# Where the rows of an expert lie in its block: one after the other, or eight partitions apart

## The chip, the cores and the metric

The kernel runs on one core of one Trainium2 chip. The metric is the device time of one execution in microseconds (us), the median of several runs. The core has a matrix engine (TensorE, PE in the profile), three engines for other arithmetic (VectorE: DVE, ScalarE: ACT, GpSimd: POOL), a fifth engine, SyncE (SP), that here only issues transfers, and sixteen DMA engines that move data between the device memory and the core's own memory of 128 partitions. Each engine works through its own list of instructions in order; semaphores tie the lists together.

## The reference

One layer of a streaming encoder is computed for 512 prompt tokens and 8 x 16 sample tokens, 640 in all, in float32: a mixer (a state-space scan beside band attention), cross-attention into 256 memory tokens, and a mixture of experts. Only the last bears on the change:

```python
lg = xt @ router_g_w + router_g_b            # 4 expert groups
g_idx = top_k(lg, 1)
le = einsum('td,gde->tge', xt, router_e_w) + router_e_b
top_v, top_i = top_k(le[tok, g_idx], 2)      # 2 of the 8 experts of that group
w_sel = softmax(lg)[g_idx] * softmax(top_v)
for e in range(32):                          # gates: w_sel at the two chosen, 0 elsewhere
    h = silu(xt @ wg[e]) * (xt @ wu[e])      # 1024 -> 256
    acc += gates[:, e] * (h @ wd[e])         # 256 -> 1024
```

Each of the 640 tokens chooses two of 32 experts, so 1,280 rows are to be computed. Each expert has 3 MB of weights (gate and up together 2 MB, down 1 MB).

## The kernel before

**Blocks.** The experts are computed in 17 blocks of 128 rows (`BLOCKS`, ROWS = 128). A block is divided into parts of equal size, one for each of its experts: experts 0 to 3 have 64 rows each in blocks 0 and 1, expert 4 has block 2. The other 27 experts are sorted by how many rows chose them: the five largest have a block of 128 to themselves (blocks 3 to 7), the next fourteen have parts of 64, two to a block (blocks 8 to 14), and the eight smallest parts of 32, four to a block (blocks 15 and 16). What does not fit goes to overflow blocks behind these; with the inputs here there are none. The blocks are computed in the order `TURN`: 0, 1, 2, 8, 3, 9, 10, 11, 4, 5, 12, 13, 6, 14, 15, 7, 16. The position in this order is called *place* below, from 0 to 16.

**Rows.** The router's part on VectorE gives every token's rank among those that chose the same expert. Before the change, the i-th token of an expert lies in the i-th row of its part, so that the part's rows are filled from the first on, and the rest of the part stays unused. From ranks and parts two tables are built (`tok_idx`, `out_idx`): for each block and row, the token to read and the place to write. A table is a product on TensorE of one-hots (`slot_hot`: which row; `unit_fix` and `unit_tok`: which block, times the token's number). For the fixed experts 0 to 4 the one-hots come early (L2525) and the product is `first_tables` (L619, within the first block); for the other blocks they come from `other_rows` (L2556 to L2582), which VectorE runs behind the first block, and the product is `rest_of_tables` (L627), which TensorE runs behind the gate and up product of place 1 and before the transposes for place 2. VectorE then writes the tables (`other_tables`, L2587 to L2590).

**Moving rows.** For places 1 to 16 an indirect DMA on POOL (`rows_in`, L1838) gathers the block's rows from the device memory (`xn_scratch`), one token of 1,024 floats (4,096 bytes) to a partition; for places 0 to 15 another (`rows_out`, L1843) scatters the results to `moe_scratch`. A row that is not used has an index out of range, and nothing is moved for it. The gather for place k + 2 and the scatter for place k are issued by turns, as the block goes through. The gather for place 3 is the first that needs the second table. For place 0 the rows are brought in by TensorE instead, with one-hots (`first_hot`, L2444, used at L1264), and for place 16 the results are added by TensorE with one-hots (`last_hot`).

**One block on TensorE** (`moe_tensor`): gate and up products (`GU`, L551: eight pieces of the depth, for each half 256 columns, one matmul per part), the transposes for the next block (`TX`, L545), the transposes of the hidden rows (`HT_`, L557), the down product (`DN`, L563).

**Weights.** SP issues them (`moe_loads`): a ring of five buffers for gate/up and five for down. A load of an expert's gate/up (L527) is issued when TensorE has done the gate and up products of a block and with that freed its buffers; the down load (L531) after the down product. The place-14 and place-16 blocks hold four experts each and need four loads.

Of the kernel before, what the change touches and what calls it, by code (L numbers as in the profile page):

```python
# [18 lines left out]
ALU = mybir.AluOpType  # L19
# [3 lines left out]
P = 128  # L23
# [3 lines left out]
NT = (TP + TS) // P  # L27
# [17 lines left out]
NE = NG * EPG  # L45
# [3 lines left out]
ROWS = 128  # L49
HALF = 64  # L50
FIXED = 5
BIG0, NBIG = 4, 6
RING = 5
FEW0 = 24
QUARTER = 32
BLOCKS = ([(0, 1), (2, 3)] + [(e,) for e in range(BIG0, BIG0 + NBIG)]
          + [(e, e + 1) for e in range(BIG0 + NBIG, FEW0, 2)]
          + [tuple(range(e, e + 4)) for e in range(FEW0, NE, 4)])
TURN = [0, 1, 2, 8, 3, 9, 10, 11, 4, 5, 12, 13, 6, 14, 15, 7, 16]
PLACES = [e for b in TURN for e in BLOCKS[b]]  # L60
NB_MAIN = len(BLOCKS)
NPAST = -(-(T - HALF) // ROWS)
# [8 lines left out]
ROUND = 12582912.0  # L71
# [140 lines left out]
def program(nc, x_t, x_rows, mem_t, mem_rows, dense_w, exp_gu, exp_dn, ck_t, cv, cmk_t, cmv, cols, k_gain, mk_gain,  # L212
# [3 lines left out]
    with ctx:  # L216
# [12 lines left out]
        def at(off, *dims, p0=0, p1=P):  # L229
            n = int(np.prod(dims))  # L230
            v = arena[p0:p1, off:off + n]
            if len(dims) == 1:
                return v
            names = "abcd"[:len(dims)]
            s = " ".join(names)
            return v.rearrange(f"p ({s}) -> p {s}", **{k: d for k, d in zip(names, dims)})

        def sem(name):
            return ctx.enter_context(nc.semaphore(name))

        def spread(ap, shape):

            return ap.to_broadcast(shape)
# [13 lines left out]
        def const(*dims):  # L257
            off = pos[0]
            pos[0] += int(np.prod(dims))
            assert pos[0] <= R  # L260
            return at(off, *dims)
# [22 lines left out]
        iota_slot = const(ROWS)  # L284
# [109 lines left out]
        def rt(*dims):  # L394
            off = rpos[0]
            rpos[0] += int(np.prod(dims))
            assert rpos[0] <= R + 14592
            return at(off, *dims)
# [15 lines left out]
        first_hot = [rel_ext[:, P * i:P * i + P] for i in range(3)] + [bias_new[:, 0:P], bias_s[:, 0:P]]  # L414
        first_w = d_tmp[:, 0:2 * NT].rearrange("p (t e) -> p t e", t=NT)
# [16 lines left out]
        S = {n: sem(n) for n in names}  # L432
# [16 lines left out]
        def done(eng, key):  # L449

            eng.wait_ge(product_ready, PRODUCED[key])
# [13 lines left out]

        row_f, blk_f, slot_f, v2s = (rt(2, NT) for _ in range(4))
        w12 = rt(2, NT)
        rank_sb = rt(NT + 1, NE)
        key_mul, key_add, key, place, base, cap_e, far, few = (rt(NE) for _ in range(8))
        extra, incl, ovb = rt(NE), rt(NE), rt(NE)  # L470
# [4 lines left out]
        slot_hot = [at(o, 2, NT, ROWS) for o in (QT + 6144, R + 23808)]  # L475
# [4 lines left out]
        slot_fix = at(R + 25238, 2, NT)  # L480
# [10 lines left out]
        def first_place(k):  # L491

            return sum(len(BLOCKS[b]) for b in TURN[:k])

        def columns(k):

            experts = BLOCKS[TURN[k]]
            n = ROWS // len(experts)
            return [(first_place(k) + i, n * i, n) for i in range(len(experts))]
# [3 lines left out]
        def moe_loads(sp):  # L503
# [17 lines left out]
            for k in range(NB_MAIN):  # L521
                following = [n + RING for n, _, _ in columns(k) if n + RING < NE]
                experts = [sp.value_load(place_expert[0:1, PLACES[n]:PLACES[n] + 1], min_val=0, max_val=NE - 1) for n in following]
                if following:
# [1180 lines left out]
        def _(pool):  # L1705
# [127 lines left out]
            def rows_in(k):  # L1833
                if k >= 2:
                    pool.wait_ge(moe["tx_done"], 2 * k - 2)
                if k == NFIX:
                    pool.wait_ge(drained["tab"], 2)
                g.indirect_dma_start(xg[k % 2], None, xn_dram.ap(), bass.IndirectOffsetOnAxis(tok_idx[:, TURN[k]:TURN[k] + 1], 0),  # L1838
                                     bounds_check=T - 1, oob_is_err=False).then_inc(moe[f"xg{k % 2}"], 16)

            def rows_out(k):
                pool.wait_ge(moe["ye_ready"], 2 * k + 2)
                g.indirect_dma_start(moe_dram.ap(), bass.IndirectOffsetOnAxis(out_idx[:, TURN[k]:TURN[k] + 1], 0), ye[k % 2], None,  # L1843
                                     bounds_check=2 * T - 1, oob_is_err=False).then_inc(moe[f"y_st{k % 2}"], 16)
# [31 lines left out]
        def _(dve):  # L1876
            n_chain = [0]
            v = nc.vector

            def link(ins):  # L1880
                n_chain[0] += 1
                ins.then_inc(dve_chain, 1)
                dve.wait_ge(dve_chain, n_chain[0])

            def tt(o, a, b, op):
                link(v.tensor_tensor(o, a, b, op))  # L1886
# [14 lines left out]
            for k in range(KT):  # L1901
                ins = v.tensor_scalar(hT[:, k, P:T], hT[:, k, P:T], norm_mix[:, k:k + 1], None, ALU.mult)
# [43 lines left out]
            for r in range(2):  # L1946
                for j in range(L):
                    ins = v.tensor_copy(Pv[r][:, :, j], Pw[r][:, :, L - 1 - j])
# [161 lines left out]
            for k in range(KT):  # L2110
                ins = v.tensor_scalar(memT[:, k, :], memT[:, k, :], mem_in_norm[:, k:k + 1], None, ALU.mult)
# [270 lines left out]
            for b2 in range(2):  # L2382
                for i in range(NB // 2):
                    c = TP + (2 * i + b2) * SQ
                    ins = v.tensor_copy(qblk2[:, i, b2, :, SQ * b2:SQ * b2 + SQ], qm[:, :, c:c + SQ])
# [49 lines left out]
            def ranks_out(i):  # L2435

                t0, t1 = RANKED[i]
                done(dve, ("ra", i))
                v.tensor_copy(rank_sb[:, t0:t1, :].rearrange("p a b -> p (a b)"), bank(("ra", i))[:, 0:(t1 - t0) * NE]).then_inc(drained["ra"], 1)
                dve.wait_ge(drained["ra"], i + 1)  # L2440
                for t in range(t0, min(t1, NT)):
                    link(v.tensor_scalar(first_w[:, t, :], chosen[:, t, 0:2], rstd_2[:, t:t + 1], None, ALU.mult))
                    for e in range(2):
                        v.tensor_scalar(first_hot[t][:, HALF * e:HALF * e + HALF], iota_slot[:, 0:HALF], rank_sb[:, t, e:e + 1], first_w[:, t, e:e + 1],  # L2444
                                        ALU.is_equal, ALU.mult).then_inc(S["first_hot_ready"], 1)

            link(v.memset(chosen[:, NT, :], 0.0))
# [60 lines left out]
            n2 = 2 * NT  # L2508
            flat2 = lambda a: a.rearrange("p a b -> p (a b)")
# [12 lines left out]
            tt(unit_fix[:, :, :, 0], unit_fix[:, :, :, 1], spread(tokid.unsqueeze(1).unsqueeze(3), [P, 2, NT, NFIX]), ALU.mult)  # L2522
            tt(unit_fix[:, :, :, 1], unit_fix[:, :, :, 1], spread(tok_row.unsqueeze(3), [P, 2, NT, NFIX]), ALU.mult)
            for j in range(2):
                v.tensor_tensor(slot_hot[0][:, j], spread(iota_slot.unsqueeze(1), [P, NT, ROWS]),  # L2525
                                spread(slot_fix[:, j].unsqueeze(2), [P, NT, ROWS]), ALU.is_equal).then_inc(S["table_parts_ready"], 1)

            tt(key, total, key_mul, ALU.mult)
            tt(key, key, key_add, ALU.add)
# [26 lines left out]
            def other_rows():  # L2556
                st = [P, NT, NE]
                sr = [P, 2, NT, NE]
                rank_t, row_t, over_t = rank_sb[:, 0:NT, :], lsel, rtmp[:, 0]
                tt(over_t, rank_t, spread(cap_e.unsqueeze(1), st), ALU.is_ge)  # L2560
                tt(over_t, over_t, spread(far.unsqueeze(1), st), ALU.mult)
                tt(row_t, rank_t, spread(base.unsqueeze(1), st), ALU.add)
                tt(row_t, row_t, over_t, ALU.add)
                tt(rtmp, oh, spread(row_t.unsqueeze(1), sr), ALU.mult)
                link(v.tensor_reduce(row_f, rtmp, AXX, ALU.add))

                link(v.tensor_scalar(blk_f, row_f, 1.0 / ROWS, -(ROWS - 1) / (2.0 * ROWS), ALU.mult, ALU.add))
                link(v.tensor_scalar(blk_f, blk_f, ROUND, None, ALU.add))
                link(v.tensor_scalar(blk_f, blk_f, ROUND, None, ALU.subtract))
                link(v.scalar_tensor_tensor(slot_f, blk_f, -float(ROWS), row_f, ALU.mult, ALU.add))  # L2570

                n_dyn = NU - NFIX
                unit3, slot3 = (spread(flat2(a).unsqueeze(2), [P, n2, n]) for a, n in ((blk_f, n_dyn), (slot_f, ROWS)))
                ut3, sh3 = unit_tok[:, :, :, 1].rearrange("p a b c -> p (a b) c"), slot_hot[1].rearrange("p a b c -> p (a b) c")
                tt(ut3, spread(iota_slot[:, NFIX:NU].unsqueeze(1), [P, n2, n_dyn]), unit3, ALU.is_equal)
                link(v.tensor_tensor(sh3, spread(iota_slot[:, 0:ROWS].unsqueeze(1), [P, n2, ROWS]), slot3, ALU.is_equal))
                for j in range(2):
                    ins = v.tensor_tensor(unit_tok[:, j, :, 0], unit_tok[:, j, :, 1], spread(tokid.unsqueeze(2), [P, NT, n_dyn]), ALU.mult)
                link(ins)
                for j in range(2):  # L2580
                    ins = v.tensor_tensor(unit_tok[:, j, :, 1], unit_tok[:, j, :, 1], spread(tok_row[:, j].unsqueeze(2), [P, NT, n_dyn]), ALU.mult)
                ins.then_inc(S["table_parts_ready"], 1)  # L2582

            def other_tables():
# [3 lines left out]
                for t in range(NT):  # L2588
                    v.tensor_scalar(last_tok[:, t:t + 1], moe_bank(5)[:, TURN[-1] - NFIX:TURN[-1] - NFIX + 1], NONE - P * t, None, ALU.add)
                v.tensor_scalar(out_idx[:, NFIX:NU], moe_bank(5)[:, n_dyn:2 * n_dyn], NONE, None, ALU.add).then_inc(drained["tab"], 1)  # L2590
# [152 lines left out]
```

## Time and profile before

| | |
|---|---|
| median of 3 runs | 952.05 us (951.84 to 953.39) |
| profiled execution, its own time | 949.68 us |
| its span, first to last instruction | 947.9 us |
| TensorE busy | 867.5 us (92%) |
| VectorE, ScalarE, GpSimd busy | 400.7, 209.4, 165.0 us |
| moved by DMA | 218.61 MB, mean 231 GB/s |
| granted TensorE clock, mean | 0.971 |

The profile is of one execution. A busy share over the whole span mixes stages with different limits; the stage in question, the experts, runs from 664 us to about 921 us, and behind it the two results of each token are fetched, scaled and added up. Times below are microseconds from the span's start. [...]

### The profile page before, as it was taken

To read this page: it belongs to the slowest core of one execution; us is meant where nothing else is said; L and a number is where in the kernel's file an instruction comes from. 1 tells how busy PE (TensorE), PEld (TensorE's weight loads), DVE (VectorE), ACT (ScalarE), POOL (GpSimd) and SP (SyncE) were. 2 spreads that over 40 slices of the span, in tenths; PEclk is the share of its full clock that TensorE was granted. 3 is DMA by queue.
4 is the path that set the end of the run, shared out by engine and by line. 5 is a ranking of instruction groups with operands and counts; after the bars stand their busy time and mean duration, and the time that the engine had idled before them with its cause. 6 is when DMAs were issued, how large, how long until landed. Compare 5 with 4: busy or idle time off the path is not lost.

```text
span 947.9 us, 13290 instructions
## 1 busy us (share of the span) xinstructions
PE 867.5 (92%) x4914; PEld 495.7 (52%) x4914; DVE 400.7 (42%) x1085; ACT 209.4 (22%) x503; POOL 165.0 (17%) x227
## 2 busy tenths in 40 slices
PE   5999999999999999899998999999899999982854
PEld 2444446555447554454544965557566556551521
DVE  1652388747457544454434432337841211110105
ACT  0321133221535233420111421121011111110102
POOL 0132310000126520231111200010111111110004
PEclk9999999999999999999999999999999999995987
DMA  9663042455770614751533063268899999998895
GB/s 350 270 139 72 34 121 84 165 211 152 282 306 1 267 61 153 276 179 59 212 129 133 2 226 130 112 246 352 344 418 408 393 422 424 424 422 343 330 373 199
DMA packets 43854, 218.61 MB, mean 231 GB/s; under 512 B 6925, under 2 KB 13589, under 8 KB 31296
## 3 DMA queue, kind: packets, MB, share of 16 engines
q1 hardware_dynamic: 33648, 188.56, 50.8%
q0 software_dynamic: 8128, 21.35, 7.1%
q10 hardware_dynamic: 2016, 7.86, 2.1%
q8 instruction: 40, 0.66, 0.3%
q14 instruction: 22, 0.18, 0.1%
HBM read 194.84 MB, written 27.68 MB: 235 GB/s over the span
## 4 chain that ended last, share of the span: by engine, by line
PE 83%; DMA 11%; DVE 2%; issue 1%; ACT 1%; POOL 1%; SPq 0%; ACTq 0%; POOLq 0%; DVEq 0%
PE banks L862 34%; PE banks L551 12%; PE banks L1241 7%; PE banks L563 5%; DMA arena<-in_exp_gu 5%; PE banks L892 3%; DMA arena<-in_ck_t 2%; PE banks L1222 2%; DMA arena<-in_x_t 1%; PE banks L545 1%; PE banks L1041 1%; DMA arena<-bias_scratch 1%; DMA arena<-xn_scratch,tok_idx 1%; PE banks L1030 1%; PE banks L1093 1%
## 5 line engine op out<-in xcount | busy, mean ns | idle before, releaser
L862 PE MATMUL banks<-arena 128*128 128x512 f32 (+1 forms) x816 | 352.2, 582 | 3.6 <-DVE arena L2310 3.0
L862 PEld LDWEIGHTS banks<-arena 128*128 128x128 f32 x816 | 151.7, 192 | 168.0 <-issue 162.3
L551 PE MATMUL banks<-arena 128*64 128x256 f32 (+2 forms) x1024 | 127.2, 404 | 29.2 <-DMA arena<-in_exp_gu 27.9
L551 PEld LDWEIGHTS banks<-arena 128*64 128x64 f32 (+2 forms) x1024 | 88.2, 147 | 72.3 <-issue 44.8
L1886 DVE TENSOR_TENSOR arena<-arena 128x16 f32<-128x16 f32 (+13 forms) x220 | 84.1, 382 | 85.9 <-ACT arena L1576 32.9
L563 PE MATMUL banks<-arena 128*64 128x512 f32 (+2 forms) x256 | 64.1, 613 | 8.3 <-ACT arena L1678 7.7
L1241 PE MATMUL banks<-arena 128*128 128x512 f32 x160 | 71.5, 597 | 0.0
L2619 DVE SCALAR_TENSOR_TENSOR arena<-arena,banks 128x256 f32<-128x256 f32 x17 | 7.1, 420 | 143.1 <-ACT arena L1673 143.1
L1717 POOL TENSOR_SCALAR arena<-arena 128x2 f32<-128x2 f32 (+5 forms) x35 | 7.7, 221 | 310.3 <-DVE arena L2082 116.7
L1843 POOL DMA_INDIRECT moe_scratch<-arena,out_idx x16 | 16.1, 1009 | 182.0 <-ACT arena L1683 182.0
L1241 PEld LDWEIGHTS banks<-arena 128*128 128x128 f32 x160 | 29.4, 190 | 33.7 <-issue 33.7
L892 PE MATMUL banks<-arena 128*128 128x512 f32 x80 | 36.8, 621 | 10.4 <-DMA arena<-in_dense_w 8.4
L563 PEld LDWEIGHTS banks<-arena 128*64 128x64 f32 (+2 forms) x256 | 20.8, 142 | 40.9 <-issue 29.4
L1486 ACT ACTIVATE arena<-banks,arena 128x128 f32<-128x128 f32 (+3 forms) x48 | 25.1, 525 | 54.5 <-DVE arena L2163 54.5
L1718 POOL TENSOR_TENSOR arena<-arena 128x2 f32<-128x2 f32 (+5 forms) x35 | 35.8, 1024 | 2.9
L2159 DVE TENSOR_REDUCE arena<-banks 128x1 f32<-128x256 f32 (+3 forms) x68 | 32.0, 471 | 8.0 <-PE banks L1294 5.2
L1683 ACT ACTIVATE arena<-banks 128x512 f32<-128x512 f32 x34 | 20.3, 597 | 55.8 <-PE banks L563 55.8
L892 PEld LDWEIGHTS banks<-arena 128*128 128x128 f32 x80 | 15.8, 200 | 30.6 <-issue 27.7
L1787 POOL TENSOR_SCALAR arena<-arena 128x128 f32<-128x128 f32 x32 | 19.8, 621 | 52.0 <-DVE arena L2174 32.2
L1503 ACT ACTIVATE arena<-banks 128x128 f32<-128x128 f32 (+3 forms) x48 | 20.0, 437 | 39.2 <-PE banks L1041 39.0
L2158 DVE TENSOR_TENSOR banks<-banks,arena 128x128 f32<-128x128 f32 (+1 forms) x48 | 17.2, 358 | 24.3 <-PE banks L1030 17.1
L1673 ACT ACTIVATE arena<-banks 128x256 f32<-128x256 f32 x17 | 6.5, 385 | 90.2 <-PE banks L551 90.2
(312 smaller groups left out, 988.6 us busy)
## 6 DMA issues: line engine op xcount, KB each, us to landing
arena<-in_exp_gu SPq DMA_DIRECT2D x32, 2048.0 KB, 17.3
arena<-in_exp_dn SPq DMA_DIRECT2D x32, 1024.0 KB, 21.9
arena<-in_dense_w SPq DMA_DIRECT2D x14, 2048.0 KB, 9.8
arena<-in_ck_t SPq DMA_DIRECT2D x8, 1024.0 KB, 7.3
arena<-in_cv SPq DMA_DIRECT2D x8, 1024.0 KB, 6.3
arena<-in_cmk_t SPq DMA_DIRECT2D x8, 1024.0 KB, 6.9
arena<-in_cmv SPq DMA_DIRECT2D x8, 1024.0 KB, 5.3
arena<-in_x_rows SPq DMA_DIRECT2D x2, 2560.0 KB, 14.0
```

Source lines behind the costliest of these rows:

```text
L551: last = nc.tensor.matmul(moe_bank(2 + half)[r0:r0 + n, 0:FF], x[:, k, r0:r0 + n], w[:, k, half * FF:(half + 1) * FF], start=(k == 0), sto ...
L563: last = nc.tensor.matmul(moe_bank(6 + c)[r0:r0 + n, :], ht[:, f, r0:r0 + n], w[:, f, c * 512:(c + 1) * 512], start=(f == 0), stop=(f == 1))
L862: last = nc.tensor.matmul(ps[:, 0:n], lhs(i), rhs(i), start=(i == 0), stop=(i == k - 1))
L892: last = nc.tensor.matmul(ps, hT[:, k, tok(t)], w[:, k, :], start=(k == 0), stop=(k == KT - 1))
L1241: last = nc.tensor.matmul(ps, oT[:, k, tok(i // 2)], wo2[:, k, :], start=(k == 0), stop=(k == KT - 1))
L1486: ins = A(Pb[i % 3][:, c0:c0 + n], bank(key)[:, 0:n], ACT.Exp, bias=smax[:, i % 4, 2:3], accum_out=ssum[:, i % 4, j:j + 1])
L1503: A(PT[unit % 4][:, first:first + tiles, :], src, ACT.Copy).then_inc(drained[kind], 1)
L1683: A(ye[k % 2][:, c * 512:(c + 1) * 512], moe_bank(6 + c), ACT.Copy).then_inc(moe["ye_ready"], 1)
L1718: g.tensor_tensor(dst, mean, minus_half[:, 0:n], ALU.pow).then_inc(signal, 1)
L1787: g.tensor_scalar(inv_diag[i % 4], ident, ssum[:, i % 4, 3:4], None, ALU.mult).then_inc(S["diag_ready"], 1)
L1886: link(v.tensor_tensor(o, a, b, op))
L2159: link(v.tensor_reduce(smax[:, i % 4, j:j + 1], ps[:, 0:n], AXX, ALU.max))
```

## The change

An expert's i-th row goes to row 8 (i mod m) + i / m of its part (whole division), where m is an eighth of the part's rows: 16, 8 or 4. In a part of 64 rows the first eight tokens lie in rows 0, 8, 16, ..., 56, the next eight in rows 1, 9, ..., 57. Blocks, parts, order, transfers and products stay as they are. Four places carry it out:

- `first_hot`: the one-hots of place 0 are written and compared through a pattern with steps of eight.
- `slot_hot[0]`: the same for the first table, in two halves of 64 rows, so four instructions in the place of two. (Expert 4, alone in its block, is placed as if its two halves were parts of 64.)
- `other_rows`: fourteen VectorE instructions on 128x10 or 128x20 numbers compute the new row from the old one: 1/m from the block's number, i / m by rounding, and the sum.
- a scratch tile for them.

```diff
+PAIR0, QUAD0 = 2 + NBIG, len(BLOCKS) - (NE - FEW0) // 4
+SPREAD = 8
...
+        spread_rows = rt(10 * NT)
...
                     for e in range(2):
-                        v.tensor_scalar(first_hot[t][:, HALF * e:HALF * e + HALF], iota_slot[:, 0:HALF], rank_sb[:, t, e:e + 1], first_w[:, t, e:e + 1],
+                        v.tensor_scalar(first_hot[t][:, HALF * e:HALF * e + HALF].rearrange("p (a b) -> p b a", b=SPREAD),
+                                        iota_slot[:, 0:HALF].rearrange("p (b a) -> p b a", b=SPREAD), rank_sb[:, t, e:e + 1], first_w[:, t, e:e + 1],
                                         ALU.is_equal, ALU.mult).then_inc(S["first_hot_ready"], 1)
...
             for j in range(2):
-                v.tensor_tensor(slot_hot[0][:, j], spread(iota_slot.unsqueeze(1), [P, NT, ROWS]),
-                                spread(slot_fix[:, j].unsqueeze(2), [P, NT, ROWS]), ALU.is_equal).then_inc(S["table_parts_ready"], 1)
+                for h in range(2):
+                    s4 = [P, NT, SPREAD, SPREAD]
+                    ins = v.tensor_tensor(slot_hot[0][:, j, :, HALF * h:HALF * h + HALF].rearrange("p t (a b) -> p t b a", b=SPREAD),
+                                          spread(iota_slot[:, HALF * h:HALF * h + HALF].rearrange("p (b a) -> p b a", b=SPREAD).unsqueeze(1), s4),
+                                          spread(slot_fix[:, j].unsqueeze(2).unsqueeze(3), s4), ALU.is_equal)
+                ins.then_inc(S["table_parts_ready"], 1)
...
                 link(v.scalar_tensor_tensor(slot_f, blk_f, -float(ROWS), row_f, ALU.mult, ALU.add))
+
+                per, turns = spread_rows[:, 0:n2], spread_rows[:, n2:2 * n2]
+                part, whole, low_t = (spread_rows[:, i * n2:(i + 1) * n2] for i in (2, 3, 4))
+                bf, sf_ = flat2(blk_f), flat2(slot_f)
+                v.tensor_scalar(per, bf, PAIR0 - 0.5, 1.0 / 16, ALU.is_ge, ALU.mult)
+                link(v.tensor_scalar(turns, bf, QUAD0 - 0.5, 1.0 / 8, ALU.is_ge, ALU.mult))
+                link(v.scalar_tensor_tensor(per, per, 1.0 / 16, turns, ALU.add, ALU.add))
+                tt(whole, sf_, per, ALU.mult)
+                v.tensor_scalar(part, whole, 1.0 / SPREAD, -0.498, ALU.mult, ALU.add)
+                link(v.tensor_scalar(whole, whole, -0.498, None, ALU.add))
+                link(v.tensor_scalar(spread_rows[:, 2 * n2:4 * n2], spread_rows[:, 2 * n2:4 * n2], ROUND, None, ALU.add))
+                link(v.tensor_scalar(spread_rows[:, 2 * n2:4 * n2], spread_rows[:, 2 * n2:4 * n2], ROUND, None, ALU.subtract))
+                v.scalar_tensor_tensor(low_t, sf_, float(SPREAD), whole, ALU.mult, ALU.add)
+                link(v.reciprocal(per, per))
+                tt(turns, whole, part, ALU.subtract)
+                link(v.scalar_tensor_tensor(turns, turns, float(SPREAD), per, ALU.mult, ALU.mult))
+                link(v.scalar_tensor_tensor(low_t, part, -float(SPREAD), low_t, ALU.mult, ALU.add))
+                tt(sf_, low_t, turns, ALU.subtract)
```

`link` and `tt` make VectorE wait until the instruction has written its result; without them the next one follows at once. (In `other_rows`, `whole` starts as the old row divided by m and `part` as that divided by eight; adding and subtracting ROUND rounds both to whole numbers.)

## Rows read from the trace of the kernel before

**Rows 1.** Chain of waits, late part: start, us, what, how often.
```profile
838.26 7.08 PE banks L551 x64
...
845.51 26.32 DMA arena<-in_exp_gu
...
882.79 22.23 DMA arena<-in_exp_gu
...
905.26 9.47 PE banks L551 x128
```
**Rows 2.** Table of waits, 640 to 948: who, for whom; us in total, times, longest.
```profile
PE banks L551 <- DMA arena<-in_exp_gu: 27.9, 2, 21.4
```
**Rows 3.** Timeline of SP's queue: start, us, queue, line, operation, tiles, count.
```profile
881.24 2.44 SPq L527 DMA_DIRECT2D arena<-in_exp_gu  x4
```
**Rows 4.** Windows, place 7 on: us, busy per engine; clock, DMA share, GB/s last.
```profile
747.00:748.00 1.00, 0.97 (x9) 0.73 (x7) 0.84 (x2) 0.00 (x0) 0.00 (x0) 1.00 0.72 279
757.00:759.00 2.00, 2.00 (x21) 1.11 (x18) 0.00 (x0) 0.00 (x0) 0.00 (x0) 1.00 0.88 332
759.00:866.00 107.00, 87.91 (x537) 54.66 (x536) 16.63 (x31) 15.32 (x31) 16.25 (x16) 0.95 1.01 424
862.00:866.00 4.00, 0.00 (x0) 0.00 (x0) 0.00 (x0) 0.00 (x0) 0.00 (x0) 0.50 1.00 415
866.00:882.00 16.00, 9.93 (x137) 6.02 (x138) 1.11 (x3) 0.38 (x1) 0.00 (x0) 0.69 0.44 187
878.00:879.00 1.00, 1.00 (x27) 0.63 (x20) 0.42 (x1) 0.03 (x1) 0.00 (x0) 1.00 0.20 82
879.00:880.00 1.00, 1.00 (x25) 0.59 (x21) 0.00 (x0) 0.00 (x0) 0.00 (x0) 1.00 0.14 57
880.00:881.00 1.00, 1.00 (x21) 0.42 (x13) 0.00 (x0) 0.00 (x0) 0.00 (x0) 1.00 0.08 33
881.00:882.00 1.00, 1.00 (x13) 1.00 (x10) 0.69 (x2) 0.00 (x0) 0.00 (x0) 1.00 0.00 0
```
**Rows 5.** Windows at the end of the first weight loads, before any expert rows.
```profile
657.00:658.00 1.00, 1.00 (x11) 1.00 (x11) 0.86 (x5) 0.00 (x0) 0.00 (x0) 1.00 0.93 377
...
659.00:660.00 1.00, 1.00 (x10) 0.90 (x9) 0.70 (x4) 0.27 (x2) 0.00 (x0) 1.00 0.18 74
```
**Rows 6.** Timeline of VectorE in other_rows: start, us, line, shapes, count.
```profile
685.47 0.18 DVE L2567 TENSOR_SCALAR arena<-arena 128x10 f32<-128x10 f32 x1
685.68 0.17 DVE L2568 TENSOR_SCALAR arena<-arena 128x10 f32<-128x10 f32 x1
...
686.78 1.49 DVE L2576 TENSOR_TENSOR arena<-arena 128x1280 f32<-128x1280 f32 x1
...
688.86 0.52 DVE L2581 TENSOR_TENSOR arena<-arena 128x140 f32<-128x140 f32 x2
```
**Rows 7.** Timeline of VectorE: five instructions that nothing waits for.
```profile
692.76 0.41 DVE L2589 TENSOR_SCALAR arena<-banks 128x1 f32<-128x1 f32 x5
```
**Rows 8.** Timeline of TensorE; in brackets idle time before, and what ended it.
```profile
660.41 3.79 PE L1264 MATMUL banks<-arena 128*128 128x128 f32 x32
...
668.07 2.40 PE L619 MATMUL banks<-arena 128*128 128x6 f32 x20
...
690.18 2.44 PE L627 MATMUL banks<-arena 128*128 128x56 f32 x20
...
705.50 1.09 PE L545 MATMUL banks<-arena 128*128 128x128 f32 x8 [0.55 <-DMA arena<-xn_scratch,tok_idx]
...
718.91 2.29 PE L638 MATMUL banks<-arena 128*128 128x1 f32 x20
```
**Rows 9.** Windows, just behind the product of L638.
```profile
722.00:726.00 4.00, 4.00 (x12) 1.27 (x14) 0.00 (x0) 0.55 (x1) 0.00 (x0) 0.57 1.01 427
```
**Rows 10.** Timeline of VectorE: the one-hots of place 0 and the first table.
```profile
661.20 0.54 DVE L2444 TENSOR_SCALAR arena<-arena 128x64 f32<-128x64 f32 x2
...
665.72 1.56 DVE L2525 TENSOR_TENSOR arena<-arena 128x640 f32<-128x640 f32 x2
```

## The prediction

> **What bounds the kernel now.** I read the chain of waits first. Up to 845 us it is TensorE work of the experts; then it leaves TensorE twice, for 26.3 us and 22.2 us, both times for expert weights (in_exp_gu) [rows 1]. The table of waits gives what TensorE really stood still: 27.9 us in 2 waits [rows 2], the largest idle time it has in this stage. So the expert stage has two parts: TensorE sets the pace up to place 13, and from place 14 (the first block of four experts) the DMA engines do. The second wait starts from the first: SP issues the last four loads when place 14 has been multiplied (881.2) [rows 3], and the block that needs them starts at 905.3 [rows 1]. What moves the first landing (871.8) moves the end.
>
> Next I asked by windows whether the sixteen DMA engines are full [rows 4]. They run short at 747 and at 757 to 759 us (share 0.72 and 0.88), and then not again: 759 to 866 has share 1.01 at 424 GB/s. From 866 to 882 the share sinks: 0.44 on the mean, and 0.20, 0.14, 0.08 in the last three microseconds in which anything moves. Nothing new is issued then, so this is the engines finishing one after another over 15 us. Every weight load is the same work for each engine: an earlier load without expert rows beside it runs out within 3 us (0.93 to 0.18 in three) [rows 5]. The 15 us must come from what is not spread evenly, and that is the indirect gathers and scatters of expert rows, whose unused rows move nothing. A load counts as landed when its slowest engine is done, so the wait of 26.3 us contains this unevenness. The change redistributes exactly these rows.
>
> **Price of a row.** 424 GB/s at share 1.01 is 26.2 GB/s for one of sixteen engines, so a row of 4,096 bytes is 0.156 us.
>
> **How are partitions dealt to engines?** [...] Counts come from the reference's router on its inputs; sorted into places as the kernel does it, the used rows are: place 5: 48+47, 6: 45+41, 7: 41+39, 8: 75, 9: 65, 10: 38+38, 11: 32+31, 12: 61, 13: 30+28, 14: 25+21+17+17, 15: 59. Between the last shortage (about 750) and 866 the engines move the gathers of places 8 to 15 and the scatters of 5 to 13: 1,196 rows, 75 per engine.
> [...]
> - *By fours* (partition p to engine 8(p/64) + (p/4) mod 8, whole parts): 40 rows in a part of 64 give 8, 8, 4, 4, 4, 4, 4, 4. Engine 0 gets 56 from the gathers (8,8,8,4,8,4,8,8) and 64 from the scatters (8,8,8,8,8,8,4,8,4), 120 in all; engine 1 gets 116, the least loaded 26. First and last lie 94 rows apart, 14.7 us, and the end is one or two engines.
>
> The rows say: 862 to 866 still has share 1.00, all sixteen at work; the sinking starts behind that; the last three microseconds have 0.20, 0.14, 0.08, less than three engines [rows 4]. That is by fours. [...]
>
> [...]
>
> **The change part by part.**
> 1. *Where rows go.* By fours the new order does the opposite of spreading. Row i sits at partition 8(i mod m) + i/m; while i/m is below 4, that is for the first half of a part, p/4 is even, so all these rows go to the even engines, 8 each in a part of 64. 40 rows give 8, 2, 8, 2, 8, 2, 8, 2. Each of the 17 transfers now puts 8 rows on engine 0: 136 instead of 120. The slowest engine has 16 rows more: 16 x 0.156 = **+2.5 us** at the first landing. The bounds: equal loads end up to 2 us apart [rows 5], the time of 13 rows. If engine 1 is the slow one, it ends today (116 + 13 = 129) and engine 0 after (136): 7 rows, +1.1. If it is engine 4 (100 rows today, 134 after), the end goes from 120 to 147: 27 rows, +4.2.
> 2. *Fourteen VectorE instructions in other_rows*, between the slot and the one-hots. Eleven are waited for, three are not. Neighbours of the same shape (128x10) start 0.21 us apart [rows 6], ones that nothing waits for take 0.08 each (five in 0.41) [rows 7]: 11 x 0.21 + 3 x 0.08 = 2.55, say 2.6 us. The one-hots they feed end at 688.86 + 0.52 = 689.4 [rows 6]; TensorE is through with place 1 at 690.2 and begins the table product (L627) at once [rows 8]. Cover 0.9 us (0.8 to 0.9), so TensorE now stands 2.6 - 0.9 = **1.7 us**. Behind them on VectorE is the gating of place 1, which TensorE takes only after that product; on TensorE the transposes of place 2 and all later places; on POOL the gather of place 3, which waits for the table and is the one that TensorE already waits 0.55 us for [rows 8]; on SP the next down loads. All move together, nothing before place 14 has slack to take it up. The DMA stream moves too: it runs short at 757 to 759 because SP waits for TensorE, so the later release passes on. [...]
> 3. *first_hot with strided patterns.* Ten instructions of 64 elements, 0.27 us each [rows 10]. The last pair (661.2) ends at 661.7, and TensorE, busy from 660.4 to 664.2 with two tiles of the same length, needs it at about 662.3 [rows 8, 10]: cover 0.6 us. No row has this stride; at worst twice the time, 0.5 us, at best nothing. I take nothing.
> 4. *slot_hot for the fixed blocks.* Two instructions of 640 elements (1.56 us together) [rows 10] become four of 320. With 0.78 for 640 elements and 1.49 for 1,280 [rows 6] a start is 0.07 us and 320 take 0.43: +0.15 us for the four. TensorE reaches L619 at 668.1 [rows 8], the parts are ready at 667.3: hidden by 0.8 us. At worst the four cost as much as whole ones, +1.6, of which 0.8 shows. I take nothing.
> 5. *Longer gathers.* Places 11 and 13 have 4 rows on an engine today and 8 after. The gather for place 13, and the one for 14 behind the scatter of 11, land later by 4 rows: 0.6 us by the rows alone, 3.1 if a partition of gate weights (16 KB, 0.63 us at the same rate) goes between any two. TensorE may stand at their transposes, around 833 and 845 us, for up to about 2 us. Behind that it stands 21 us for weights anyway, so nothing is added; without that cover it would be the whole of it.
>
> Sum, against the profiled execution (949.68, span 947.9): +2.5 + 1.7 = **+4.2 us**, so 953.9. That execution lies 2.4 us below the median of the runs (952.05); on the median's scale 956.2. The second wait keeps its length, since its loads are issued by place 14 itself and start on an empty queue, as today (share 0.00 at 881 [rows 4]). The clock is low in either wait before and after.
>
> **Rivals.**
> [...]
> 2. *The rows are not what decides* (gathers and scatters dealt by different rules, or in turn): the slowest engine keeps about its load, and only the stop remains, 0 to 1.7 us: **953.0**. Against it: the tail of loads alone is 3 us.
> 3. *Slower by the clock and the stop*: the new wait before the table product drops the clock, TensorE comes 3.4 us late and the rows cost 4.2: +7.6, **959.7**. It decides if the profile after has a clock of 0.5 around 692 to 698.
>
> **How the numbers follow.** My forecast 0.62 (own range 953.5 to 959), rival 1 0.17, rival 2 0.14, rival 3 0.07. About 0.2%, 1.9 us, is what a measurement can tell from no change. Faster is rival 1, 0.17. Same: most of rival 2 and the low edge of mine (row cost near 0), 0.10 + 0.04 = 0.14. Slower: the rest, 0.69. The range takes in rival 2 and mine and the lower part of rival 3, and leaves rival 1 out: 950.5 to 959.5.
>
> **What would show it.** Right: after 866 the DMA share falls in a step to about one half (eight engines done) and stays there for 15 us, instead of sinking evenly; the landing for place 14 comes near 876; TensorE stands about 1.7 us before the table product, with fourteen short instructions on VectorE before it. Wrong: a tail of 3 to 4 us and a landing near 865 (rival 1), or the same slope as now (rival 2).

## The result, and the profile after

The changed kernel takes 960.47 us (median of 4 runs, 959.15 to 961.38), the kernel before 951.94 beside it (4 runs, 949.39 to 953.39): ratio 1.0100, interval 1.0081 to 1.0119, so 9.5 us slower (7.7 to 11.3). 956.2 was predicted, with 959.5 as the upper end of the range. The direction was right, the size about half of what came. The profiled execution took 959.15 us, with a span of 957.3 (before 949.68 and 947.9).

The table of waits, 640 to 960, with the columns of [rows 2]:
```profile
PE banks L554 <- DMA arena<-in_exp_gu: 32.9, 2, 24.8
```
The two waits for weights are 5.0 us longer in all: the first 24.8 instead of 21.4, the second (total less the longest) 8.1 instead of 6.5.

The chain of waits around the first, as in [rows 1]:
```profile
843.35 7.08 PE banks L554 x64
...
850.60 29.75 DMA arena<-in_exp_gu
880.58 8.65 PE banks L554 x128
```
TensorE starts place 13 at 843.35 instead of 838.26: 5.1 us of the loss lie ahead of the wait. The block of four experts starts at 880.58, 8.5 later than before, where the chain has
```profile
872.07 9.01 PE banks L551 x128
```

The end of the full stretch, windows with the columns of [rows 4]:
```profile
866.00:868.00 2.00, 0.00 (x0) 0.00 (x0) 0.00 (x0) 0.00 (x0) 0.00 (x0) 0.50 1.02 420
868.00:870.00 2.00, 0.00 (x0) 0.00 (x0) 0.00 (x0) 0.00 (x0) 0.00 (x0) 0.50 0.61 256
870.00:872.00 2.00, 0.00 (x0) 0.00 (x0) 0.00 (x0) 0.00 (x0) 0.00 (x0) 0.50 0.49 205
...
878.00:880.00 2.00, 0.00 (x0) 0.00 (x0) 0.00 (x0) 0.00 (x0) 0.00 (x0) 0.50 0.54 229
...
886.00:888.00 2.00, 2.00 (x44) 1.23 (x40) 0.42 (x1) 0.23 (x1) 0.00 (x0) 1.00 0.42 176
888.00:890.00 2.00, 2.00 (x32) 1.34 (x25) 0.49 (x2) 0.00 (x0) 0.00 (x0) 1.00 0.07 29
```
The next to last number is the DMA share, the mean over the sixteen engines, and ahead of it stands the granted clock as a share of the full one. The DMA share is full up to 868, falls to a half within 2 us, stays there until 888 (0.42 to 0.61), and then falls to 0.07. So eight of the sixteen engines are done some twenty microseconds before the other eight. Before, it sank evenly [rows 4].

VectorE: the one-hots of the first table, then the first and the thirteenth of the fourteen new instructions, the fourteenth together with the instruction behind it, and the one-hots of the second table (start, us, line, shapes, count, as in [rows 6] and [rows 10]):
```profile
668.86 2.50 DVE L2531 TENSOR_TENSOR arena<-arena 128x320 f32<-128x320 f32 x4
...
689.04 0.17 DVE L2583 TENSOR_SCALAR arena<-arena 128x10 f32<-128x10 f32 x1
...
691.17 0.17 DVE L2595 SCALAR_TENSOR_TENSOR arena<-arena 128x10 f32<-128x10 f32 x1
691.38 0.65 DVE L1889 TENSOR_TENSOR arena<-arena 128x10 f32<-128x10 f32 x2
692.06 1.49 DVE L2602 TENSOR_TENSOR arena<-arena 128x1280 f32<-128x1280 f32 x1
```
The fourteen hold up what follows by 2.5 us (689.04 to 691.58, where the next instruction starts). The four pieces of 320 elements take 2.50 us, the two of 640 before 1.56.

TensorE, first block and table product, columns as in [rows 8]:
```profile
679.10 0.44 PE L560 MATMUL banks<-arena 128*128 128x128 f32 x2 [1.88 <-DVE arena L2648]
...
694.72 3.36 PE L630 MATMUL banks<-arena 128*128 128x56 f32 x20 [1.73 <-DVE arena L2607]
697.87 1.93 PE L548 MATMUL banks<-arena 128*128 128x128 f32 x8
...
705.33 7.17 PE L554 MATMUL banks<-arena 128*128 128x256 f32 x32
...
712.34 1.04 PE L548 MATMUL banks<-arena 128*128 128x128 f32 x8
```
TensorE stands 1.73 us before the table product (L630), and the product then takes 3.36 us instead of 2.44, the transposes behind it 1.93 instead of 1.09. The windows say why:
```profile
692.00:696.00 4.00, 2.27 (x22) 1.67 (x18) 3.31 (x8) 0.00 (x0) 0.00 (x0) 1.00 0.97 407
696.00:703.00 7.00, 6.53 (x27) 4.59 (x28) 1.99 (x9) 0.38 (x1) 1.03 (x1) 0.51 1.03 438
703.00:707.00 4.00, 4.00 (x20) 2.06 (x17) 0.00 (x0) 1.19 (x2) 0.15 (x1) 1.00 1.00 426
```
From 696 to 703 the granted clock is at the lower of the two levels that the trace records (0.5 and 1; 0.51 on the mean of the stretch); before, that stretch had none of it.

Not all of the profiled difference is the change. Both executions have two clock falls ahead of everything that was changed, near 360 and 518 us; before they last 3.4 us each, in this one 6.8, and the expert stage starts 3.1 us later. On the other side the profile before has two falls of 3.4 us within the stage, at 671 and 722 us, that this one lacks. The first slows the up products of place 0 (5.36 us instead of 3.67) and so hides a part of the wait behind them (L557, 0.60 us). TensorE before, with the start of place 2 as the last line:
```profile
670.40 5.36 PE L551 MATMUL banks<-arena 128*64 128x256 f32 x32
676.36 0.44 PE L557 MATMUL banks<-arena 128*128 128x128 f32 x2 [0.60 <-DVE arena L2622]
...
697.78 7.17 PE L551 MATMUL banks<-arena 128*128 128x256 f32 x32
```
The runs of the kernel before lie between 948.4 and 954.0 us, with mean clocks of 0.973 and 0.967 at these two ends.

### The profile page after: what moved, and what is told of

The parts are those of the page before. It is cut to its first block, busy times and chain, and to the rows that moved or that the text cites. A ratio compares the mean times of both kernels' runs of the same rounds, so it can differ in the third digit from the quotient of the medians.

```text
span 957.3 us, 13306 instructions
## 1 busy us (share of the span) xinstructions
PE 868.1 (91%) x4914; PEld 498.0 (52%) x4914; DVE 404.1 (42%) x1101; ACT 209.2 (22%) x503; POOL 164.9 (17%) x227
## 4 chain that ended last, share of the span: by engine, by line
PE 81%; DMA 11%; DVE 4%; issue 1%; ACT 1%; POOL 1%; SPq 0%; ACTq 0%; POOLq 0%; DVEq 0%
PE banks L865 34%; PE banks L554 10%; PE banks L1244 7%; PE banks L566 6%; DMA arena<-in_exp_gu 3%; DMA arena<-in_exp_dn 3%; PE banks L895 3%; DMA arena<-in_ck_t 2%; PE banks L1225 2%; PE banks L548 1%; DMA arena<-in_x_t 1%; PE banks L1044 1%; DMA arena<-bias_scratch 1%; PE banks L1033 1%; PE banks L1096 1%
## 5 line engine op out<-in xcount | busy, mean ns | idle before, releaser
L554 PE MATMUL banks<-arena 128*64 128x256 f32 (+2 forms) x1024 | 124.3, 394 | 34.2 <-DMA arena<-in_exp_gu 32.9
L1889 DVE TENSOR_TENSOR arena<-arena 128x16 f32<-128x16 f32 (+14 forms) x223 | 84.6, 380 | 86.0 <-ACT arena L1579 32.9
L1489 ACT ACTIVATE arena<-banks,arena 128x128 f32<-128x128 f32 (+3 forms) x48 | 25.1, 525 | 56.6 <-DVE arena L2166 56.6
L2161 DVE TENSOR_TENSOR banks<-banks,arena 128x128 f32<-128x128 f32 (+1 forms) x48 | 17.2, 359 | 25.3 <-PE banks L1033 17.1
## 6 DMA issues: line engine op xcount, KB each, us to landing
arena<-in_exp_dn SPq DMA_DIRECT2D x32, 1024.0 KB, 23.2
```

Source lines behind the costliest of these rows:

```text
L554: last = nc.tensor.matmul(moe_bank(2 + half)[r0:r0 + n, 0:FF], x[:, k, r0:r0 + n], w[:, k, half * FF:(half + 1) * FF], start=(k == 0), sto ...
L1489: ins = A(Pb[i % 3][:, c0:c0 + n], bank(key)[:, 0:n], ACT.Exp, bias=smax[:, i % 4, 2:3], accum_out=ssum[:, i % 4, j:j + 1])
```

## Experiments

Traces with the old and the new places of rows are compared in the section behind this one.

**deal: how are partitions dealt?** Gathers and scatters of 16 KB rows, one at a time, with the rows in use chosen by partition; the kernel's computation is left out.
```
lt(m, p, 32); put(0)                  # partitions 0..31
lt(m, p, 64); put(1)                  # 0..63
lt(m, low8, 4); lt(a, p, 64); ...     # 32 rows: p < 64 and p mod 8 < 4
g.indirect_dma_start(tile, None, rows, at(i), ...)   # three each, then scatters
```


> Leaves the whole computation out. Eight index tables, each used for three indirect gathers and three scatters of 16 KB rows, one transfer in flight at a time; what differs is which partitions have a row in range. A row of 16 KB is 0.61 us on one engine, so the time to landing tells how many rows the busiest engine has. Dealing by fours (partition p to engine 8(p/64) + (p/4) mod 8): p < 32 is the short one (4 rows each on 8 engines); p < 64, p < 64 with p mod 8 < 4, all 128, p mod 8 < 4 (64 rows), the 8 rows with p < 64 and p mod 32 < 4, and p mod 32 < 16 all have 8 rows on the busiest engine, so they land together, about 2.4 us later than p < 32; the 8 rows p < 8 (4 each on two engines) are as short as p < 32. [...]

The instructions of three sets, and their time from issue to landing:
```profile
L286 POOL DMA_INDIRECT tile<-in_dense_w,idx x3: 990/992/1299, 18.4 to 145.8; - x3
DMA to landing us min/median/max: 5.1/5.1/5.5
...
L287 POOL DMA_INDIRECT tile<-in_dense_w,idx x3: 989/989/992, 24.7 to 151.7; - x3
DMA to landing us min/median/max: 7.5/7.6/7.6
...
L288 POOL DMA_INDIRECT tile<-in_dense_w,idx x3: 989/989/989, 33.0 to 160.1; - x3
DMA to landing us min/median/max: 7.6/7.7/7.8
```
L286 is partitions 0 to 31, L287 is 0 to 63, L288 every second group of four of the latter. A packet of 16 KB takes 0.61 us (median of the 2,400 in the trace's packet records, in no view). 32 rows in a run take 5.1 us; 32 rows spread by the change's pattern take 7.7, as long as 64 rows in a run (7.6). So the pattern doubles the load of the engines it meets. The other sets agree: eight rows at p < 64 and p mod 32 < 4, by fours all on one engine, take 7.7 us as well, and the eight rows p < 8 only 5.4, so eight neighbouring partitions do not share one engine. All 128 partitions take 8.5, 0.9 more than the rule gives. The scatters agree too (32 rows in a run 4.4 us, spread 6.8; the two sets of eight rows 6.8 and 4.4). So the indirect transfers of this run are dealt by fours, as the prediction read it from the tail.

**instr_only: the fourteen instructions alone**, their result unused, rows where they were:
```
+                per, turns = spread_rows[:, 0:n2], spread_rows[:, n2:2 * n2]
+                ... (the 14 instructions of the change)
-                tt(sf_, low_t, turns, ALU.subtract)
+                tt(turns, low_t, turns, ALU.subtract)
```


> The kernel before with the fourteen added VectorE instructions, whose result goes to the scratch tile: rows, one-hots and first table as before. My theory (instructions and rows both cost): TensorE stands about 1.8 us before the table product; with it the clock may fall behind that product, up to 2.8 us more, and a later fall of the clock (1.5 us) may drop out. The landing for place 14 then moves with TensorE: +1.8 to +4.6, so 953.7 to 956.5. Rival (the rows cost nothing, the loss is VectorE and the clock): about all of the loss, +7 to +8.5, 959 to 960.5.

952.25 (12 runs) against 949.79: ratio 1.0015 (1.0001 to 1.0029), 1.4 us (0.1 to 2.8). That is less than the 1.8 to 4.6 us expected, and the rival (+7 or more) is out. TensorE's timeline, and the windows behind the stop:
```profile
693.99 2.64 PE L630 MATMUL banks<-arena 128*128 128x56 f32 x20 [1.73 <-DVE arena L2602]
696.42 1.93 PE L548 MATMUL banks<-arena 128*128 128x128 f32 x8
```
```profile
696.00:703.00 7.00, 6.53 (x24) 3.61 (x25) 1.99 (x9) 0.41 (x2) 1.04 (x1) 0.51 1.03 441
```
Stop and clock fall as in the changed kernel, with the rows as before: they come from the instructions.

**rows_only: the whole change, the table product moved** behind the transposes for place 2 and those of the hidden rows:
```
-                if k == 1:
-                    rest_of_tables()
                 ...
+                if k == 1:
+                    rest_of_tables()
```


> The changed kernel with the table product of place 1 moved behind the transposes of the hidden rows, so that TensorE has 1.5 us more work before it needs the result of the fourteen instructions. My theory: no stop before the table product, and what is left is the rows (3.2 us at the first wait for weights, 1.3 us at the second, by the profile of the changed kernel) and up to 0.9 us of the strided one-hots: +4 to +6, 956 to 958; the share of the DMA engines still sinks in a step to about one half before place 14. Rival (the rows cost nothing): 952 to 953.5.

957.45 (6 runs): ratio 1.0063 (1.0040 to 1.0087), 6.0 us (3.8 to 8.3).
```profile
692.32 1.09 PE L548 MATMUL banks<-arena 128*128 128x128 f32 x8
694.91 0.44 PE L560 MATMUL banks<-arena 128*128 128x128 f32 x2 [1.50 <-DVE arena L2648]
695.18 2.34 PE L630 MATMUL banks<-arena 128*128 128x56 f32 x20
```
```profile
696.00:703.00 7.00, 7.00 (x39) 4.21 (x39) 1.80 (x9) 1.19 (x2) 1.48 (x2) 1.00 1.03 439
```
```profile
710.29 1.09 PE L548 MATMUL banks<-arena 128*128 128x128 f32 x8 [2.08 <-DMA arena<-xn_scratch,tok_idx]
```
The move did not do what I meant it to. The gating of place 1, queued on VectorE behind the fourteen, is now what TensorE stands for (L560, 1.50 us); so the kernel still pays the stop. The clock stays at 1.00, with the narrow product no longer right behind the stop. But the table comes later, and TensorE waits 2.08 us for the gather of place 3, where it waited 0.55 before [rows 8]. So this run is the change without the fall, but with a new wait of about 1.5 us, and the time that was expected came in part by other terms.

**before_moved: control**, the same move in the kernel before.

> The kernel before with the same move of the table product, as the control of rows_only: no stop is there to be taken away, the table and the gather for place 3 come about 1.4 us later, TensorE may wait up to that for the gather. All theories: 0 to +1.4, 952 to 953.4.

951.01 (12 runs): ratio 1.0009 (0.9993 to 1.0024), 0.9 us (-0.7 to 2.3): too small to tell, though in its trace TensorE waits 1.87 us for the gather of place 3.

**strided_only: the strided one-hots alone**, with the rows as before:
```
-  v.tensor_tensor(slot_hot[0][:, j], spread(iota_slot.unsqueeze(1), [P, NT, ROWS]), ...)
+  for h in range(2):
+      ins = v.tensor_tensor(slot_hot[0][:, j, :, HALF * h:...].rearrange("p t (a b) -> p t b a", b=SPREAD), ...)
```


> The kernel before with the strided form of first_hot and slot_hot alone: written and compared in steps of eight, but each number against itself, so that every row stays where it was; no added instruction in other_rows. In the changed kernel the four one-hot instructions of the first table took 2.50 us and not 1.56, and TensorE stood 1.9 us and not 0.6 before the hidden transposes of place 0. My theory: 0.9 us later on TensorE from place 0 on, of which at most that reaches the landing for place 14: 0 to +0.9, 949.8 to 950.7, and 2.5 us for the four in the profile. Rival (the stride is the larger part of the loss): +2 or more.

951.38 (12 runs) against 951.54: ratio 1.0009 (0.9994 to 1.0025), too small to tell; the medians alone would have the other sign.
```profile
667.16 2.67 DVE L2530 TENSOR_TENSOR arena<-arena 128x320 f32<-128x320 f32 x4
```
The trace has the cost on VectorE: 2.67 us against 1.56 [rows 10]. TensorE stands 2.11 us before the hidden transposes of place 0, where it is 1.43 with whole pieces.

**fours: the spread that fits the dealing**, row i at 4(i mod 8) + i/8 of each 32 partitions, so that by fours eight neighbours lie on eight engines. It is a constant order of the list that the one-hots are compared with, so nothing is added in the stage:
```
+  v.tensor_copy(iota_deal.rearrange("p (a g c) -> p a g c", a=4, g=8), iota_slot.rearrange("p (a c g) -> p a g c", a=4, g=8))
-  ... spread(iota_slot[:, 0:ROWS] ...) == slot
+  ... spread(iota_deal ...) == slot
```


> The kernel before with the one-hots compared against a constant list (one copy of 128 elements, made earlier), so that within every 32 partitions row i goes to 4(i mod 8) + i/8: neighbours eight engines apart by fours. No instruction is added in the stage. By fours the busiest engine has 107 rows at the first landing and not 120, the blocks with one expert still filling one half: 13 x 0.156 = -2.0, 947.8, with a range of 0 to -3. [...]

948.24 (12 runs, 951.54 beside it): ratio 0.9970 (0.9953 to 0.9988), 2.9 us faster (1.1 to 4.5).

**fours_halves: in addition, in blocks of one expert** rows alternate between the two halves of the partitions, that is, between the two groups of eight engines (seven instructions, table product moved as above).

> As fours, and in blocks of one expert the rows go by turns to the two halves of 64 partitions; that takes seven instructions in other_rows (six waited for, 1.4 us), and the table product of place 1 is behind the transposes of the hidden rows, so that TensorE does not stand for them. By fours the busiest engine has 83 rows and not 120 at the first landing (-5.8 us), and 11 and not 16 in the second wait (-0.8): -5 to -7, 943 to 945, and the DMA share falls to zero within some 4 us behind the stretch, the landings of place 14 close together. [...]

945.23 (8 runs): ratio 0.9935 (0.9913 to 0.9956), 6.2 us faster (4.2 to 8.3). Both spreads by fours beat the kernel before, this one by more. Its waits and windows:
```profile
PE banks L553 <- DMA arena<-in_exp_gu: 21.5, 2, 14.1
```
```profile
872.00:874.00 2.00, 2.00 (x28) 1.04 (x24) 0.00 (x0) 0.00 (x0) 0.00 (x0) 0.60 0.97 406
874.00:876.00 2.00, 2.00 (x44) 1.24 (x40) 0.24 (x1) 0.38 (x1) 0.00 (x0) 1.00 0.98 406
876.00:878.00 2.00, 2.00 (x44) 1.26 (x40) 0.18 (x1) 0.00 (x0) 0.00 (x0) 1.00 0.90 377
878.00:880.00 2.00, 1.98 (x26) 1.24 (x18) 0.99 (x2) 0.00 (x0) 0.00 (x0) 1.00 0.43 119
```
The engines are nearly full until 878 and end together: no tail. The first wait is 14.1 us instead of 21.4; 2.3 of the difference is the earlier landing (869.5 instead of 871.8), the rest is TensorE, which comes 5.0 us later in this trace. The second wait is not shorter by 0.8, as expected, but 7.4 us instead of 6.5.

**before_kept and after_kept: the second wait.** The last two scatters that lie beside its loads move nothing:
```
-  ... bounds_check=2 * T - 1, oob_is_err=False)
+  ... bounds_check=0 if k in (14, 15) else 2 * T - 1, oob_is_err=False)
```


> Kernel before, but the expert rows of places 14 and 15 are not written out (their scatters move nothing): left out of the computation. Asked: why the second wait is longer after the change. From the issue of the last four gate and up loads to the landing of the one that the block waits for, the profiles so far have 23.2 to 24.4 us with the rows as before and 25.0 to 25.4 with the rows of the change. Theory S (the rows of the two scatters stand on the same engines as these loads): without them 22.7 to 23.3 here and in the pair kernel after_kept, no difference over 0.4. Theory R (one engine is late for another reason): 23.2 to 24.4 here, 25 or more there. Up to place 14 nothing is changed: the slowest engine should land the first awaited load 7.4 to 8.9 us behind the mean of the sixteen, and that mean 25.0 to 25.9 us behind the start of place 13's gate and up product on TensorE.

> Changed kernel, but the expert rows of places 14 and 15 are not written out. Second wait: theory S 22.7 to 23.3 us from issue to landing, theory R 25 or more. Up to place 14 it is the changed kernel again: TensorE stands 1.7 to 1.9 us before the table product, then the clock falls for 6.8 us at about 696 (if the stop is what brings it), the slowest engine is 10.3 to 11.5 us behind the mean at the first awaited load, and the mean 25.0 to 25.9 us behind the start of place 13's product.

One run each: 948.82 and 960.44 us. The waits of before_kept, then of after_kept:
```profile
PE banks L551 <- DMA arena<-in_exp_gu: 28.8, 2, 22.4
```
```profile
PE banks L554 <- DMA arena<-in_exp_gu: 29.8, 2, 23.2
```
The second waits are 6.4 and 6.6 us. With the scatters they are 6.0 to 7.2 in six traces with the old places of rows, and 8.1, 7.7 and 8.2 in the three with the new. From issue to landing it is 23.7 and 23.9 here; with the scatters 23.2 to 24.4 and 25.0 to 25.6. So the difference goes with the rows of these two scatters, though not to the level that theory S named (22.7 to 23.3). With 16 rows on the fullest engine before and after, the count alone doesn't say why the new places cost more; that stays open.

**instr_again, instr_third, after_again: does the clock fall every time?** The same code as instr_only and as the change.

> The kernel of instr_only once more, for its trace: fourteen instructions added, their result unused, rows as before. Its timed rounds gave 1.4 us (0.1 to 2.8) over before, its one trace 1.8 of stop and 2.9 of clock fall behind it. If the stop brings the fall every time, the clock is 0.5 from about 696 to 703 here too and the time is about 4 us over the before beside it; if the fall comes only in some executions, a trace without it stands 1 to 2 us over before. The other terms: mean of the sixteen completions 25.0 to 25.9 us behind the start of place 13's product, the last engine 7.4 to 8.9 behind the mean.

> A third trace of instr_only, for the same question: a clock of 0.5 from about 696 to 703 and about 4 us over the before beside it, or no fall there and 1 to 2 us.

> The changed kernel once more, for its trace: the fall at 696 has come in both traces of this code so far. If it comes every time: clock 0.5 from about 696 to 703. Without it the time should be some 2.3 us below 960.5. The last engine 10.3 to 11.5 us behind the mean at the first awaited load, a second wait of 7.7 to 8.1 us.

956.77, 953.02 and 958.55 us; the kernel before took 952.11 beside them. The stop is 1.73 us in all three. The fall comes in all three, at 699, 695 and 695 us, 6.8 us long in the first and the third, 3.4 in the second. With the earlier ones that is six of six traces in which the stop stands right before the table product, and none of the seven others has it there. The fall behind the later product of one column (L638 before) came in two of the six and in four of the seven others: so where the clock has fallen at 696 it seems to fall there less often, and a part of the cost comes back.

Two more falls in the stage have no such stop in front of narrow products. At 671 us the kernel before has one right behind twenty products of 6 columns (L619) without a stop, the only one of the thirteen traces. At 710 us fours_halves has one 0.4 us behind a stop of 2.18 us, at transposes of 128 columns; stops of 1.87 and 2.08 us at the same place in before_moved and rows_only brought none.

## Why the prediction was right or wrong

For each load the trace records sixteen updates of a semaphore (in no row of a view). Those of the first awaited load are spread from 855.7 to 871.8 us before; after the change they make two clusters of exactly eight, 858.3 to 860.4 and 877.4 to 880.3, and between these the DMA share stands near one half (0.49 at 870, 0.54 at 878). So each is taken here as the end of one engine. TensorE starts the block behind the last of them, at 872.07 and 880.58. They split the landing into three parts:

| trace | rows | place 13 starts on TensorE | mean of the 16, behind that | last engine, behind the mean |
|---|---|---|---|---|
| before | old | 838.2 | 25.3 | 8.3 |
| before_moved, strided_only, before_kept | old | 838.9, 837.8, 837.1 | 25.9, 25.8, 25.7 | 8.2, 8.9, 8.9 |
| instr_only, _again, _third | old | 842.6, 845.6, 842.4 | 25.3, 25.2, 24.8 | 7.4, 8.1, 7.0 |
| after, after_again, after_kept | new | 843.4, 842.8, 845.6 | 25.5, 25.6, 25.1 | 11.5, 11.2, 10.3 |
| rows_only | new | 842.9 | 25.1 | 10.3 |
| fours | by fours | 840.0 | 25.1 | 5.2 |
| fours_halves | and halves | 843.2 | 25.3 | 1.0 |

The fourth column hardly moves (24.8 to 25.9). So the landing comes when TensorE reaches place 13, plus 25 us, plus the unevenness of the engines.

1. *Where rows go: right, in mechanism and size.* The last engine stands 8.1 us behind the mean with the old places (seven traces) and 10.8 with the new (four): +2.7, where 2.5 was predicted from 16 rows of 0.156 us. The count also gives the levels. The fullest engine has 45 rows more than the mean before (7.1 us), 61 after (9.6), 32 in fours (5.0), 8 in fours_halves (1.3); measured are 8.1, 10.8, 5.2 and 1.0. At this landing row places are thus worth a loss of 2.7 us or a gain of 7. The 0.17 for a faster kernel has nothing in the runs behind it.
2. *The stop: 1.7 predicted, 1.73 measured.* That it passes on in full, with nothing in the full stretch to take it up, is right too: the table's fourth column stands still while TensorE is 4 to 5 us late (in the profiled pair 3.1 of it from the falls ahead of the stage).
3. **The step that failed: what the stop costs besides itself.** The sum charged the bare stop of 1.7 and nothing for the clock. Rival 3 took 3.4 for both, 1.7 of it by the one fall of 3.4 us behind L638 (0.57 over 4 us [rows 9]), and got a chance of 0.07. The fall came in each of six traces, and in five of them lasts 6.8 us. TensorE's lag behind the kernel before grows across it by 3.0 us in the profiled pair (4.5 at L630, 7.5 at the start of place 2, 705.33 against 697.78). With 1.5 in the one short case, the mean is about 2.8. Some of it returns: 0.5 at the gather that TensorE waited for before [rows 8], and some 0.4 at L638's fall, which comes rarer (1.4 to 1.7 us each, 2 of 6 against 4 of 7; with so few traces this can be chance). That leaves 1.9 us net where the sum had nothing.
4. *slot_hot at nothing: wrong.* Four pieces cost 0.94 more on VectorE, not 0.15, and the gating of place 0 stands behind them: TensorE waits 1.88 us at L560, and 1.43 in traces with whole pieces (instr_again, fours, fours_halves), as here in fours:
```profile
678.57 0.44 PE L558 MATMUL banks<-arena 128*128 128x128 f32 x2 [1.43 <-DVE arena L2624]
```
That is +0.45. The 0.60 of the profile before is no measure for it, because of the fall at 671. The prediction looked only at the table product (L619) as the one who waits, not at the gating behind it on the same engine.
5. **A second step that failed: the second wait at nothing.** It was to keep its length because its loads start on "an empty queue". It is 8.0 us on the mean against 6.5: +1.5, and this goes with the scatters of places 14 and 15, which run beside these loads and which I had left out.
6. *Longer gathers and first_hot*: nothing of them shows on TensorE's timeline.

Sum: 1.73 (stop) + 2.8 - 0.5 - 0.4 (clock and what it gives back) + 0.45 + 2.7 + 1.5 = 8.3 us, beside 8.5 between the medians and 9.5 (7.7 to 11.3) by the ratio. For rows_only, without the fall, it is 1.5 (stop) + 1.5 (gather of place 3) + 0.45 + 2.7 + 1.5 = 7.7, measured 6.0 (3.8 to 8.3), with the medians 7.7 apart. For instr_only 1.73 + 2.8 - 0.9 = 3.6, less about 0.6, since the last engine stands 7.5 behind the mean there, and not 8.1: 3.0, above the measured 1.4 (0.1 to 2.8; the medians are 2.5 apart). With falls as short as in instr_third it is 1.7. The runs' mean granted clock (0.9690 over its 12, 0.9709 over the 23 beside it) makes by an estimate some 3.7 us (give or take 2) more at the lower level in a run, where a fall of 6.8 each time, less the rarer one at L638, would make about 6. So in its timed runs the fall is likely shorter than in the traces, or not always there; what decides that stays open.

Rival 3 was the case that happened, at 959.7 for a measured 960.5, with a different split: it took 4.2 us for the rows and 3.4 for stop and clock. That it comes so close is luck in part: its 4.2 us were 27 rows at the first landing, where 2.7 us were measured, and it left the second wait at nothing too. The signs named ahead came as named: the step to a half, TensorE's stop, fourteen instructions. The landing came at 880.3 rather than 876, since TensorE was late by more (3.1 of its 5.1 us from the falls ahead of the stage).

## What to carry to other kernels

Before spreading rows over partitions, learn which partitions share a DMA engine and count rows per engine over all transfers in the stretch: a pattern that looks even by partition put these rows on half the engines (32 rows 7.7 us instead of 5.1). Price a new wait on TensorE with the clock of the trace (here 1.73 us of stop and some 2.8 of clock behind it, with a narrow product in between), take more than one trace for that price, and follow each lengthened instruction to everything queued behind it on its engine, not only to the one reader that it was made for. Where a load is waited for, split its landing into the mean engine and the last one: here the first moved with TensorE and the second with the places of rows.

## What the runs showed of the hardware

- In deal the indirect transfers dealt partitions to engines in groups of four, in both directions: 32 gathered rows of 16 KB land after 5.1 us in a run and after 7.7 in every second group of four of 64 partitions (scatters 4.4 and 6.8).
- A stop of 1.72 or 1.73 us before twenty products of 56 columns was followed by a fall of the clock to 0.5 in six of six traces, for 3.4 or 6.8 us; a stop of 1.50 with two products of 128 columns between it and the same narrow products was not (one trace). Which of the two, order or length, decides was not tried.
- Comparing into a stride of eight f32 elements: 320 elements take 0.63 us in a strided piece (2.50 for four; 2.67 in strided_only); from the contiguous ones of [rows 6] and [rows 10] 0.43 were estimated.
- The clock falls near 360 and 518 us last 3.4 or 6.8 us from one execution to the next, ahead of anything changed here.
